# Attention by pairs of heads: masks on 32 rows and sums and value halves on 64 columns of the TensorE array

**Profiler page.** The page is one execution under the profiler, slowest core; times in us unless marked ns, Lnnn a source line. Parts: engine busy times, 40 slices in busy tenths (PEclk is TensorE's granted clock), DMA queues, the critical chain, the costliest instruction groups (busy, mean ns, idle before and its releaser), DMA issues.

```text
span 1607.7 us, 24260 instructions; the slowest of 8 cores (1582.3 to 1607.7 us)
## 1 busy us (share of the span) xinstructions
PE 1385.0 (86%) x7106; PEld 680.1 (42%) x7248; DVE 880.4 (55%) x1287; ACT 759.2 (47%) x1447; POOL 576.7 (36%) x451
## 2 busy tenths in 40 slices
PE   4799787889899997869988898999867889998697
PEld 2344333444344443335554344554323445553243
DVE  2466475432232646748886964653376927652553
ACT  3525525877343364257775651234454631235543
POOL 0163001443463620021002543443543435552726
PEclk9999999999899999989999999999988999999999
DMA  7733105322585111040224659695119898883137
GB/s 207 143 51 60 27 1 102 111 65 68 164 282 105 27 27 27 1 81 1 86 93 152 222 158 205 150 245 134 27 27 271 291 187 192 198 178 73 27 126 267
DMA packets 141614, 195.20 MB, mean 121 GB/s; under 512 B 29120, under 2 KB 104656, under 8 KB 141264
## 3 DMA queue, kind: packets, MB, share of 16 engines
q1 hardware_dynamic: 94272, 157.29, 32.8%
q0 software_dynamic: 47216, 36.35, 16.0%
HBM read 164.93 MB, written 48.23 MB: 133 GB/s over the span
## 4 chain that ended last, share of the span: by engine, by line
PE 56%; DVE 16%; issue 9%; ACT 7%; DMA 6%; SPq 2%; POOL 2%; DVEq 1%; ACTq 0%; POOLq 0%; another core or an unknown queue 0%
PE psd L1046 8%; PE psd L1660 6%; PE psf L1660 6%; PE psd L1233 5%; PE psd L1769 5%; DVE hT L627 4%; PE psf L1046 4%; DVE Y L605 3%; PE psd L1705 2%; PE psd L1044 2%; PE psd L1755 2%; PE psd L1742 2%; DVE hb L772 2%; PE psd L1215 2%; PE psf L326 2%
## 5 line engine op out<-in xcount | busy, mean ns | idle before, releaser
L1046 PE MATMUL psd<-hT,wr 128*128 128x512 bf16 x830 | 196.7, 379 | 3.7 <-ACT Y L1313 2.2
L1215 PE MATMUL psd<-R,Vt 128*128 128x512 bf16 (+3 forms) x308 | 109.8, 356 | 31.7 <-ACT R L1387 29.3
L1387 ACT ACTIVATE R<-psd 128x512 bf16<-128x512 f32 (+3 forms) x214 | 112.3, 537 | 39.0 <-PE psd L1190 21.2
L997 POOL TENSOR_TENSOR gaT<-Y,gaT 128x512 bf16<-128x512 f32 x32 | 38.1, 1191 | 245.0 <-DVE Y L818 245.0
L1046 PEld LDWEIGHTS psd<-hT,wr 128*128 128x128 bf16 x848 | 82.5, 98 | 100.8 <-issue 5.0
L1660 PE MATMUL psd<-hT,wr 128*128 128x512 bf16 x495 | 121.0, 383 | 4.7 <-ACT Vt L336 1.9
L1660 PE MATMUL psf<-hT,wr 128*128 128x512 bf16 x499 | 120.3, 380 | 2.4 <-DVE gbT L1887 1.7
L388 ACT ACTIVATE qkT<-psd 128x1024 bf16<-128x1024 f32 x64 | 65.6, 1024 | 113.7 <-PE psd L1233 61.3
L408 POOL TENSOR_TENSOR Y<-Y 128x1024 f32<-128x1024 f32 x32 | 76.8, 2403 | 106.6 <-DVE Y L402 106.6
L1216 PE MATMUL psd<-R,onesb 128*128 128x512 bf16 (+3 forms) x317 | 112.8, 356 | 2.3 <-ACT R L1387 1.6
L968 POOL TENSOR_TENSOR qkT<-Y 32x512 bf16<-32x512 f32 x64 | 80.6, 1260 | 78.7 <-DVE Y L512 78.5
(11 more groups left out here) (232 smaller groups left out, 3017.3 us busy)
## 6 DMA issues: line engine op xcount, KB each, us to landing
out<-Y SPq DMA_DIRECT2D x32, 512.0 KB, 3.8
out<-qkT SPq DMA_DIRECT2D x32, 512.0 KB, 3.7
Y<-x SPq DMA_DIRECT2D x26, 512.0 KB, 5.9
wr<-e_w_in POOLq DMA_DIRECT2D x12, 1024.0 KB, 10.8
xb<-x SPq DMA_DIRECT2D x22, 512.0 KB, 4.3
Y<-blob_scratch SPq DMA_DIRECT2D x32, 320.0 KB, 5.7
qkT<-x SPq DMA_DIRECT2D x16, 512.0 KB, 6.2
R<-tab_scratch SPq DMA_DIRECT2D x32, 256.0 KB, 5.4
```

The lines of the kernel that those rows point to most:

```text
L1046: ins = e.matmul(psf[4 + n % 3][:], lhsT=w[:, k, m * 128:(m + 1) * 128], rhs=hT[:, k, c * 512:(c + 1) * 512], start=(k == 0), stop=(k == 7))
L1215: e.matmul(psf[2 + hq % 2][:, off:512], lhsT=Vt[:, kt, h * 128:(h + 1) * 128], rhs=PT[n % 3][:, off:512], start=(kt == 0), stop=last)
L1387: e.activation(out=PT[n % 3][:, off:512], in_=(psf[0], psf[1], psf[6])[n % 3][:, off:512], func=AF.Exp, scale=scale).then_inc(a_p, 1)
```

**Starting point.**

| what | value |
|---|---|
| median of 3 runs | 1608.84 us (1605.07 to 1654.5) |
| profiled execution: its own time | 1609.71 us |
| profiled execution: span, slowest core (all cores) | 1607.7 us (1582.3 to 1607.7) |
| TensorE matmul busy | 1385.0 us (86%) |
| VectorE busy | 880.4 us (55%) |
| ScalarE busy | 759.2 us (47%) |
| GpSimd busy | 576.7 us (36%) |
| chain that ended last, by engine | TensorE 56%, VectorE 16%, issue 9%, ScalarE 7%, DMA 6% |

**Reference program.**

```python
gate = jnp.einsum('bshd,bnhd->bshn', q, kbar)          # past blocks only
_, idx = lax.top_k(gate, 3)
s_sel = jnp.where(mc[..., None], q . k_selected * scale, NEG)
s_own = jnp.where(causal, q . k_own * scale, NEG)
p = jax.nn.softmax(jnp.concatenate([s_sel, s_own], axis=-1), axis=-1)
att = (p . v) * silu(ga)                               # then concatenated with the pooling branch, @ w_out
```

**Change tried.** An item is now a pair of heads (80 items instead of 160).

- Scores: one 128x128 matmul for each of the two heads, as before, into the two banks of a double bank (two double banks instead of three single ones). The two mask matmuls use only the 32 rows of their head (`tile_position=(32 * h, 0)`).
- One exponential covers both heads.
- Sums: two matmuls with 64 columns of ones, head a into partitions 64a to 64a+63 of one bank. Values: the 128 value columns of a head are taken in two halves u of 64; half u of both heads goes to one bank. Each has `tile_position=(0, 64 * a)`. There is one set of sum and value banks instead of two.
- The columns of `w_in` for the gate and the rows of `w_out` are permuted on the host to the new order of halves.
- The end of a pair: ScalarE takes Ln of the sums after the first exponential of the next pair, and Exp after the second. In b = 0 VectorE multiplies values by gate out of the banks and GpSimd by the reciprocal; in b = 1 ScalarE copies the values out and GpSimd does both multiplications.
- In b = 1 VectorE runs layer 1's set-up as one sequence, in another order, with no attention work between.
- The output projection waits for the gated values by groups of four row tiles, not for all of them.
- The last pooling matmul goes to another bank, and the second scores of a sequence are issued after it.

```diff
-                        bk = sb[n % 3]
-                        if n >= 3:
-                            e.wait_ge(a_p, oi + n - 2)
...
-                        e.matmul(bk[:, off:512], lhsT=qkT[:, 4 + h, kt * 128:(kt + 1) * 128], rhs=qkT[:, h, q0:q1], start=True, stop=False)
-                        ins = e.matmul(bk[:, off:512], lhsT=E[:, 8 * h + kt // 2, :], rhs=Mrow[:, q0:q1], start=False, stop=not diag)
-                        if diag:
-                            ins = e.matmul(bk[:, off:off + 128], lhsT=identb[:], rhs=trineg, start=False, stop=True)
+                        bk = psd[n % 2]
+                        if n >= 2:
+                            e.wait_ge(a_p, oi + n - 1)
+                        for a in range(2):
+                            e.matmul(bk[:, a * 512 + off:a * 512 + 512], lhsT=qkT[:, 4 + 2 * hp + a, kt * 128:(kt + 1) * 128], rhs=qkT[:, 2 * hp + a, q0:q1],
+                                     start=True, stop=False)
+                        if kt >= 4 * qc:
+                            for a in range(2):
+                                e.matmul(bk[:, a * 512 + off:a * 512 + off + 128], lhsT=identb[:], rhs=trineg, start=False, stop=False)
+                        for a in range(2):
+                            h = 2 * hp + a
+                            rows = slice(32 * h, 32 * h + 32)
+                            ins = e.matmul(bk[:, a * 512 + off:a * 512 + 512], lhsT=E[rows, kt // 2, :], rhs=Mrow[rows, q0:q1], start=False, stop=True,
+                                           tile_position=(32 * h, 0))
                         ins.then_inc(a_s, 1)
+
+                    def values(n):
+
+                        qc, hp, kt = items[n]
+                        pi = 2 * qc + hp
+                        off = max(0, kt * 128 - qc * 512)
+                        first, last = kt == 0, kt == 4 * qc + 3
+                        e.wait_ge(a_p, oi + n + 1)
+                        if first and pi:
+                            e.wait_ge(a_ln, 8 * b + pi)
+                        for a in range(2):
+                            e.matmul(psf[6][64 * a:64 * a + 64, off:512], lhsT=onesb[:, 0:64], rhs=PT[n % 3][:, a, off:512], start=first, stop=last,
+                                     tile_position=(0, 64 * a))
+                        for u in range(2):
+                            if first and pi:
+                                e.wait_ge(a_ot, 16 * b + 2 * (pi - 1) + u + 1)
+                            for a in range(2):
+                                c0 = (2 * hp + a) * 128 + 64 * u
+                                ins = e.matmul(psf[4 + u][64 * a:64 * a + 64, off:512], lhsT=Vt[:, kt, c0:c0 + 64], rhs=PT[n % 3][:, a, off:512],
+                                               start=first, stop=last, tile_position=(0, 64 * a))
+                        ins.then_inc(a_pv, 1)
...
-                    for n in range(NI):
-                        if n + 2 < NI:
+                    scores(1)
+                    e.wait_ge(i_gb, 16 * (b + 1))
+                    for n in range(NP):
+                        values(n)
+                        if n + 2 < NP:
                             scores(n + 2)
...
-                        e.matmul(psf[2 + hq % 2][:, off:512], lhsT=Vt[:, kt, h * 128:(h + 1) * 128], rhs=PT[n % 3][:, off:512], start=(kt == 0), stop=last)
-                        e.matmul(psf[4 + hq % 2][:, off:512], lhsT=onesb[:], rhs=PT[n % 3][:, off:512], start=(kt == 0), stop=last).then_inc(a_pv, 1)
...
-                        e.activation(out=PT[n % 3][:, off:512], in_=(psf[0], psf[1], psf[6])[n % 3][:, off:512], func=AF.Exp, scale=scale).then_inc(a_p, 1)
-                        if kt == 1 and hq:
-                            hq_sum(hq - 1)
...
+                        e.activation(out=PT[n % 3][:, :, off:512], in_=psd[n % 2][:, :].rearrange("p (a q) -> p a q", a=2)[:, :, off:512],
+                                     func=AF.Exp, scale=scale).then_inc(a_p, 1)
+                        if pi and kt == 0:
+                            sums(pi - 1)
+                        elif pi and kt == 1:
+                            inverse(pi - 1)
```

More of the change, by code:

```diff
@@ L29, in host_consts @@
     c["trineg"] = np.where(kk <= qq, 0.0, NEGB).astype(np.float32)
-    esel = np.zeros((128, 32, 128), np.float32)
+    esel = np.zeros((128, 8, 128), np.float32)
     onesm = np.zeros((128, 4, 128), np.float32)
@@ L35, in host_consts @@
         for n in range(8):
-            esel[32 * h + n, 8 * h + n, :] = 1.0
+            esel[32 * h + n, n, :] = 1.0
     c["esel"] = esel
@@ L260, in loadl1 @@
             e.dma_start(out=dst, in_=src.rearrange("(k p) n -> p k n", p=128)).then_inc(w_ld[j % 3], 16)
-        NI = 160
+        NP = 80
         def l1_stats(e, j, tt):
@@ L320, in su_group @@
             if n == 0:
-                e.wait_ge(*((l_gt, 32) if j else (a_p, 2 * NI)))
+                e.wait_ge(*((l_gt, 32) if j else (a_p, 2 * NP)))
             elif n == 4:
@@ L333, in su_evict @@
             if n == 0:
-                e.wait_ge(*((s_gm, 16) if j else (a_pv, 2 * NI)))
+                e.wait_ge(*((s_gm, 16) if j else (a_pv, 2 * NP)))
             bank = psf[6] if n < 4 else psf[4 + (n - 4) % 3]
@@ L413, in layer0 @@
             scale = 1.0 / math.sqrt(HD)
-            items = [(qc, h, kt) for qc in range(4) for h in range(4) for kt in range(4 * qc + 4)]
-            NI = len(items)
+            items = [(qc, hp, kt) for qc in range(4) for hp in range(2) for kt in range(4 * qc + 4)]
             hf = hT[:, :, :].rearrange("p k t -> p (k t)").bitcast(F32)
@@ L418, in layer0 @@
             r8 = Region(R8)
-            E, ropeC, Mrow = r8.bf("E", 32, 128), r8.f("ropeC", SEQ)[0:32, :], r8.bf("Mrow", SEQ)
+            E, PT = r8.bf("E", 8, 128), [r8.bf(f"PT{i}", 2, 512) for i in range(3)]
+            ropeC, Mrow = r8.f("ropeC", SEQ)[0:32, :], r8.bf("Mrow", SEQ)
             selall, stab = r8.f("selall", 8, 4, 32), r8.f("stab", 1024)
-            PT = [r8.bf(f"PT{i}", 512) for i in range(3)]
             onesm, poolw = r8.bf("onesm", 4, 128), r8.bf("poolw", 4, 128)
@@ L436, in layer0 @@
             sqt = [Y[:, 2624:3136].bitcast(BF16).rearrange("p (h t) -> p h t", h=2), Y[:, 3136:3648].bitcast(BF16).rearrange("p (h t) -> p h t", h=2)]
-            lns, rinv, ot = Y[:, 2048:2560], Y[:, 2560:3072], Y[:, 3072:3584]
+            ot, rinv = Y[:, 2048:3072].rearrange("p (u q) -> p u q", u=2), Y[:, 3072:3584]
             ropeS = xb[0:32, :, :].rearrange("p a n -> p (a n)")
@@ L469, in layer0 @@
             at = {}
-            s0 = (40, 78, 106, 135)
-            at_pe = {s0[q] + 3 + 4 * st: (q, st) for q in range(4) for st in range(4)}
-            at_act = {s0[q] + (0, 2, 5, 9, 13, 17)[st]: (q, st) for q in range(4) for st in range(6)}
+            s0 = (23, 38, 53, 69)
+            at_pe = {s0[q] + 3 * st: (q, st) for q in range(4) for st in range(4)}
+            at_act = {min(s0[q] + (-1, 0, 2, 5, 8, 11)[st], NP - 1): (q, st) for q in range(4) for st in range(6)}
             loads = ((lrB, o_lamre_B), (liB, o_lamim_B), (dtB, o_dt_B), (jtab, cd["jtab"]), (mS, cd["maskS"]))
@@ L581, in gate @@
                         e.wait_ge(i_act, 64 * b + 32 + 2 * q + 2)
-                        e.scalar_tensor_tensor(out=gbT[:, g, c * 512:(c + 1) * 512], in0=psf[2 + q % 2][:], scalar=pscale[:, g:g + 1],
+                        e.scalar_tensor_tensor(out=gbT[:, g, c * 512:(c + 1) * 512], in0=psf[4 if q == 15 else 2 + q % 2][:], scalar=pscale[:, g:g + 1],
                                                in1=gbT[:, g, c * 512:(c + 1) * 512], op0=ALU.mult, op1=ALU.mult).then_inc(i_gb, 1)
@@ L775, in setup_toeplitz @@
                     at["T", q] = n[0]
[L777 to L824, removed]
+                def setup_dve():
+                    setup_angles()
+                    setup_input()
+                    setup_ca(0)
+                    setup_g(0)
+                    setup_turns()
+                    setup_toeplitz(0)
+                    setup_ca(1)
+                    setup_g(1)
+                    setup_rotations(0)
+                    setup_toeplitz(1)
+                    setup_ca(2)
+                    setup_g(2)
+                    setup_rotations(1)
+                    setup_ca(3)
+                    setup_g(3)
+                    setup_toeplitz(2)
+                    setup_rotations(2)
+                    setup_toeplitz(3)
+                    setup_rotations(3)
@@ new lines, in attend @@
+                def attend():
+                    for n in range(NP):
+                        qc, hp, kt = items[n]
+                        pi = 2 * qc + hp
+                        if n % 5 == 2:
+                            scale_rows(1, n // 5)
+                        if kt == 4 * qc + 3:
+                            e.wait_ge(a_pv, n + 1)
+                            if pi:
+                                e.wait_ge(a_ga, 2 * pi)
+                            for u in range(2):
```

(120 more changed lines are left out.)

**Effect.** The kernel now needs 4.2% more time.

The changed kernel is slower: 1679.38 us median (1671.13 to 1811.54, five runs) against 1608.84 us. The ratio is 1.0424, 95% interval 1.0385 to 1.0463.

A forecast was written before the change was run, and what follows sets the result against it. TensorE was taken to bound the first attention stage, with waits mostly through VectorE in the second. About 18 us from the first sequence and 22 from the second, together 40, gave 1568 us, range 1530 to 1606.

The forecast's parts named there:

- 40 were forecast: Whole kernel: about 18 us saved in the first sequence and about 22 us in the second, together 40 us.
- the forecast for the second sequence: Second sequence: VectorE loses multiplications and waits between heads, and the output projection starts early; about 22 us saved.
- loses 11 us of multiplications and its waits between heads: VectorE in the second sequence: 11 us of multiplications and its waits between heads go, part of about 22 us.
- the earlier output: Second sequence: the output projection starts early, part of the saving of about 22 us; not priced by itself.
- The attention of the first sequence: First sequence: shorter TensorE matmuls and fewer waits, less shape changes and pair-end stalls; net about 18 us saved.
- 29 less 24 for the tiles: TensorE's main matmuls over a sequence: about 117 to 88 us, 29 us less; 80 x 3 shape changes give 24 us back.
- at most 20 for the waits: First stage: exponentials lose 80 fixed parts, 13 us, which should remove most of TensorE's 20 us of waiting.
- less 8 at the pair ends: Single set of sum and value banks: each of the eight pair ends costs about 1 us of stall.
- The price of the shape changes: TensorE, three array shape changes per item: priced at 0.1 us each, 24 us per sequence.
- the forecast's way to end slower: Column halves do not overlap: 2.2 us per item against 1.72, kernel about 1650 us; chance of over 2% slower 0.12.

**Why the prediction was wrong.**

The main cause of the slowdown is not in the attention's arithmetic. Layer 1's set-up runs in four quarters, and in the second sequence the change has VectorE make each quarter's rotation table after its Toeplitz part (one part of the quarter's blob, a table that SyncE stores to DRAM for layer 1), for the first two quarters after the next quarter's products as well; before, the rotation table came first. SyncE issues the rotation table's store ahead of the blob's, so the finished blob waits for the table; ScalarE waits for the blob's store before it refills the buffer; and the exponentials, on which TensorE waits, are behind that on ScalarE. Three such waits take 67.3 us. With the two kinds of stores swapped in the changed kernel, and nothing else, the ratio to the kernel before fell from 1.0424 to 1.0027; with the rotations put back ahead it fell to 0.9892, that is 17 us faster than before where 40 were forecast; and in the kernel before, with its attention untouched, late rotations alone brought 1.0443.

- **The step that failed** is the forecast for the second sequence: VectorE "loses 11 us of multiplications and its waits between heads", and with the earlier output that was to save about 22 us. The prediction read the new set-up as the old work without interruptions and looked at VectorE's busy time only. It did not follow who consumes each part in which order, and so had no term for the late stores. That stage grew instead, by 66.8 us of attention and, since the output now waits for the last rotation table, by 10.7 us up to the last output matmul. Nor did VectorE's busy time there fall by 11 us: it was 133.9 us in the 178 us of before and 134.3 us in the 248 us of after.
- **Even with the order restored, the second sequence gains little**: 171.7 to 167.4 us, and 83.4 to 82.4 us for the output, not 22 us. VectorE is busy for 135.1 of 170 us there, and two lines of its set-up (L627, its products, and L772, the Toeplitz sums) make up 70% of the chain of waits in 676 to 850 us (43.4 + 14.9 + 9.7 + 2.0). Its 16 multiplications, 11.2 us before, are gone, but the set-up's own products became longer: the 48 on 512 and 576 elements took 36.4 us before and 46.0 us with the rotations first. The longer ones are those that run beside GpSimd, which now does both multiplications (busy for 42.3 us in this stage, 23.8 before). In the changed kernel:

```profile
802.16 0.76 DVE L627 TENSOR_TENSOR hT<-hT 128x576 f32<-128x576 f32 x1
803.38 5.76 DVE L627 TENSOR_TENSOR hT<-hT 128x576 f32<-128x576 f32 x4 [0.46 <-DVE hT L627]
803.99 2.79 POOL L995 TENSOR_TENSOR Y<-Y,gaT 128x512 f32<-128x512 f32 x2 [41.16 <-ACT Y L1402]
```

  One product takes 0.76 us alone; of the next four, three run wholly beside GpSimd's multiplications (two more of these follow at 806.74) and take 1.53, 1.53 and 1.64 us. So most of what moving the multiplications saved came back on VectorE as longer instructions. This is read from the traces; no run took GpSimd's multiplications away.
- **The attention of the first sequence went as forecast, in size**: 18 us were predicted (the terms as given, 29 less 24 for the tiles, at most 20 for the waits and less 8 at the pair ends, come to 17), 16.8 us were measured from first to last exponential. TensorE's wait at the matmuls that first use an exponential fell from 19.8 us to 6.7 us, of which 1.8 us is for exponentials. But 5.8 us were given back before the second sequence's first exponential. On core 3, where this stretch grew by 11.0 us, after the first three row tiles of the output projection, TensorE waited 12.2 us for VectorE (L402), and VectorE 19.7 us (10.2 us before) for the load of the norm weights, which SyncE issues behind the stores of GpSimd's convolution weights: at 408.2 us, though the output projection had begun at 393.5. This part was read from the two traces and not tried by itself.
- **The price of the shape changes was right**: a pair of heads on one key tile goes through three shapes of the array, and 0.1 us was assumed for each change from one place in the trace before; a full item with tiles took 1.63 us, 0.34 us above its six slots of 0.215 us. So the halves do overlap, and the forecast's way to end slower, halves that do not overlap and nine slots, did not come. What the tiles bring, 1.72 to 1.63 us on a full item, is 2.8 us on the first stage; 5 us per sequence (29 less 24) was forecast. Most of the 16.8 us is thus not the small tiles: a kernel with pairs and one exponential, but full-array matmuls in place of the tiles (masks and sums of the heads then run together), already takes 140.5 us where the kernel before took 154.0. How the rest divides between fewer exponentials and the other changes was not tried.
- **The clock followed the waits.** The granted clock was 0.79 over the second stage of the changed kernel, against 0.94 before, and 0.50 (the lower of TensorE's two levels, 1.2 GHz) in 820 to 840 us, where TensorE was busy for 2.0 of 20 us while it waited. With the rotations first, and so without the waits, it was 0.93. What the lower clock itself added to the 62 us was not separated.

The Trainium skill, "TensorEngine Tiling (Array Packing)", section Key Properties, says that changing the tiling mode drains the engine and that different tiles run in parallel. The trace agrees as far as it goes: 0.34 us are lost at three changes, though it does not show that a drain is what takes them, and the item has six slots of 0.215 us where ten matmuls one after the other would take ten.

**What to carry to other kernels.**

When a change reorders work on one engine, list for each product who waits for it and in which order those consumers run; a queue that issues its stores in program order turns a late product into a late neighbour. An instruction that waits on ScalarE in the middle of a loop holds up everything behind it, so its condition has to be met by a wide margin. Before small tiles are used, count the changes of shape per item: three at about 0.11 us took back 0.34 of the 0.43 us that two saved slots were worth. Work moved from VectorE to GpSimd is not simply gone from VectorE: look at what VectorE's instructions take beside it.

**What was not expected of the hardware.**

A change between shapes of the array costs 0.1 to 0.135 us in this loop. Where it happens, the weight load is not ahead of its matmuls: in the changed kernel the load for the scores starts at 323.23 and the scores at 323.24, whereas in the kernel before the load for a value matmul starts at 776.08 and the matmul at 776.30, a slot later. A load takes about 0.1 us, so an exposed load would have the size of the loss; that this is the reason was not tested. The overlap itself is nearly complete: the two sum matmuls on 64 columns start at 322.46 us and the values 0.24 us later, against 0.215 us for a single matmul of 512 columns.
